# Attention's six gate products per step, issued in two pieces of three

**Trace summary.** One profiled execution on the slowest core, in us unless ns is written; L12 is line 12 of the kernel. 1 busy time (PEld: TensorE's weight loads), 2 busy tenths in 40 slices (PEclk: granted clock), 3 DMA queues, 4 the chain that ended last, 5 costly groups with the idle time before them and its releaser, 6 DMA issues.

```text
span 950.6 us, 13016 instructions
## 1 busy us (share of the span) xinstructions
PE 933.8 (98%) x4684; PEld 787.6 (83%) x4684; DVE 466.0 (49%) x876; ACT 405.2 (43%) x732; POOL 186.4 (20%) x179
## 2 busy tenths in 40 slices
PE   5999999999999999999999999999999999999997
PEld 5888888888888888888888889988888888888885
DVE  6358655462555555556567758132232232333345
ACT  5444245343566656666655355122222222322332
POOL 3333353344133424343410001000000000000000
PEclk9999999999999999999999999999999999999999
DMA  7222526222323232364246651122323323223222
GB/s 270 79 96 75 179 102 222 89 89 89 102 76 106 76 107 84 121 236 149 78 166 251 251 183 54 49 89 90 108 88 99 99 88 110 89 89 108 91 88 90
DMA packets 36557, 111.81 MB, mean 118 GB/s; under 512 B 4196, under 2 KB 6820, under 8 KB 35756
## 3 DMA queue, kind: packets, MB, share of 16 engines
q1 hardware_dynamic: 35820, 107.50, 33.5%
q10 hardware_dynamic: 688, 3.67, 1.3%
HBM read 97.30 MB, written 13.66 MB: 117 GB/s over the span
## 4 chain that ended last, share of the span: by engine, by line
PE 97%; DVE 1%; ACT 1%; DMA 0%; issue 0%; POOL 0%; DVEq 0%; ACTq 0%; POOLq 0%
PE bank L1671 27%; PE bank L1672 27%; PE bank L1673 27%; PE bank L686 3%; PE bank L678 2%; PE bank L703 2%; PE bank L701 1%; PE bank L677 1%; PE bank L1754 1%; PE bank L1705 1%; DMA xs<-x_in 0%; PE bank L1689 0%; DVE x L1647 0%; PE bank L1874 0%; PE bank L1932 0%; PE bank L617 0%
## 5 line engine op out<-in xcount | busy, mean ns | idle before, releaser
L1671 PE MATMUL bank<-h_hi,w_lo 128*128 128x512 f32 x664 | 262.5, 395 | 0.0
L1672 PE MATMUL bank<-h_lo,w_hi 128*128 128x512 f32 x664 | 258.8, 390 | 0.0
L1673 PE MATMUL bank<-h_hi,w_hi 128*128 128x512 f32 x664 | 258.8, 390 | 0.0
L944 ACT ACTIVATE w_hi<-w_raw 128x1024 fp32r<-128x1024 f32 (+1 forms) x85 | 89.5, 1053 | 146.5 <-PE bank L1673 146.0
L1673 PEld LDWEIGHTS bank<-h_hi,w_hi 128*128 128x128 f32 x664 | 124.7, 188 | 26.9
L1671 PEld LDWEIGHTS bank<-h_hi,w_lo 128*128 128x128 f32 x664 | 124.8, 188 | 25.2 <-issue 2.3
L1672 PEld LDWEIGHTS bank<-h_lo,w_hi 128*128 128x128 f32 x664 | 124.9, 188 | 22.8
L880 POOL TENSOR_TENSOR w_lo<-w_raw,w_hi 128x1024 fp32r<-128x1024 f32 x33 | 79.6, 2412 | 127.6 <-ACT w_hi L944 127.6
L1157 ACT ACTIVATE w_hi<-w_raw 128x1024 fp32r<-128x1024 f32 x36 | 38.2, 1062 | 152.3 <-PE bank L1673 152.3
L887 POOL TENSOR_TENSOR sc<-sc,ast 128x512 f32<-128x512 f32 (+1 forms) x96 | 66.2, 721 | 133.9 <-DVE ast L592 100.6
L570 DVE CUSTOM_DVE_ANT_0 sc<-bank,fullb 128x512 f32<-128x512 f32 (+1 forms) x96 | 47.0, 489 | 81.1 <-PE bank L678 79.3
(11 more groups left out here) (313 smaller groups left out, 1603.9 us busy)
## 6 DMA issues: line engine op xcount, KB each, us to landing
w_raw<-wpack SPq DMA_DIRECT2D x144, 512.0 KB, 3.3
gate_logits<-gl_out SPq DMA_DIRECT2D x24, 256.0 KB, 2.1
gl_in<-gate_logits SPq DMA_DIRECT2D x24, 256.0 KB, 5.3
near_bias<-near_bias ACTq DMA_DIRECT2D x1, 2880.0 KB, 14.0
xs<-x_in SPq DMA_DIRECT2D x4, 512.0 KB, 6.6
fullb<-near_bias SPq DMA_DIRECT2D x16, 128.0 KB, 2.4
ckx<-cks SPq DMA_DIRECT2D x16, 128.0 KB, 2.6
ob<-gla_out SPq DMA_DIRECT2D x2, 1024.0 KB, 6.4
```

The costliest lines, as they stand in the source:

```text
L944: sa.activation(split_weights(c)[0][:, 0:n], raw[:, s, 0:n], ACT.Copy).then_inc(w_hi, 1)
L1671: mm(out, ll, rh, start=start, stop=False, skip_group_check=True)
L1672: mm(out, lh, rl, start=False, stop=False, skip_group_check=True)
L1673: return mm(out, lh, rh, start=False, stop=stop, skip_group_check=True)
```

**Old kernel.**

| what | measured |
|---|---|
| median of 3 runs (lowest to highest) | 953.78 us (952.61 to 953.86) |
| the profiled execution: time, its span | 952.27 us, 950.6 us |
| TensorE products, busy over the span | 933.8 us (98%) |
| TensorE's share of the chain that ended last | 97% |
| stretch 300 to 350 us (attention): TensorE / VectorE / ScalarE / GpSimd busy | 50.00 / 28.75 / 32.64 / 20.42 of 50 us |
| granted TensorE clock in that stretch | 1.00 |
| TensorE's waits on other engines, whole program | 9.8 us at L1689, 0.8 us at L1754; none at attention's lines |

**Reference program.**

```python
h = rmsnorm(x, norm_mix_pre[layer])
(a_q, ..., c_q, c_k, c_v, mg) = jnp.split(h @ w_in[layer], split_points, axis=-1)
...
s_sel = jnp.einsum('bgrqd,bgqkd->bgrqk', qc, k_sel) + b_sel   # "s" passes; s_w: "w"; MoBA: "m"
p_sel = masked_softmax(s_sel, (d_sel >= 0)[:, :, None])
o_sel = jnp.einsum('bgrqk,bgqkd->bgrqd', p_sel.astype(v_sel.dtype), v_sel)
...
g = jax.nn.sigmoid(mg).reshape(b, s, N_BRANCHES, D_MODEL)
merged = g[:, :, 0] * (o_a @ w_branch_a) + g[:, :, 1] * (o_b @ w_branch_b) + g[:, :, 2] * (o_c @ w_branch_c)
```

**Change tried.** The body that issued two blocks (six products) at the end of a step becomes a function that issues one block (three products). It is called twice per step: between the score products and the transposes, and behind the value product. The waits of a gate tile, on its weights and on its bank, go with the first block of the tile. The number and the shapes of all products stay as they were.

```diff
+            def gate_part(u, k):
+                f, r = divmod(u, UNITS_PER_GATE)
+                c = C_GATE + f
+                if k == 0:
+                    te.wait_ge(w_hi, c + 1)
+                    lo_split(te, c)
+                    if f >= 2:
+                        te.wait_ge(gl_copied, f - 1)
+                last = three(gate_bank(f)[:, :], wh[:, c % 2, k * P:k * P + P], wl[:, c % 2, k * P:k * P + P],
+                             hh[:, k, :], hl[:, k, :], k == 0, k == KD - 1)
+                if k == KD - 1:
+                    last.then_inc(w_used, 1)
...
                     mm(score_bank(u)[:, 0:m], query(n)[:, cols], k1[:, 0:m], start=False, stop=True).then_inc(s_full, 1)
+                    gate_part(u, 2 * (u % UNITS_PER_GATE))
                 v = u - T_LAG
...
                 if u < len(UNITS):
-                    f, r = divmod(u, UNITS_PER_GATE)
-                    c = C_GATE + f
-                    if r == 0:
-                        te.wait_ge(w_hi, c + 1)
-                        lo_split(te, c)
-                        if f >= 2:
-                            te.wait_ge(gl_copied, f - 1)
-                    for k in (2 * r, 2 * r + 1):
-                        last = three(gate_bank(f)[:, :], wh[:, c % 2, k * P:k * P + P], wl[:, c % 2, k * P:k * P + P],
-                                     hh[:, k, :], hl[:, k, :], k == 0, k == KD - 1)
-                    if r == UNITS_PER_GATE - 1:
-                        last.then_inc(w_used, 1)
+                    gate_part(u, 2 * (u % UNITS_PER_GATE) + 1)
                 elif u < len(UNITS) + PV_LAG:
```

**Estimate beforehand.** The prediction took TensorE, always busy in attention, as the bound. A cost of 1.2 us behind narrow scores, less a little given back by transposes, was counted as 0.7 us, for 954.5 us, range 952.6 to 956.4.

**Outcome.** The kernel needs nearly the same time, 0.18% more.

| | before | after |
|---|---|---|
| median of 19 runs (lowest to highest) | 952.89 us (951.79 to 954.53) | 955.11 us (953.63 to 957.66) |
| ratio, 95% interval | | 1.0018 (1.0012 to 1.0024) |
| span of the profiled execution | 950.6 us | 952.8 us |
| TensorE products, busy over the span | 933.8 us | 935.4 us |
| start of the first to start of the last score product | 217.68 us | 219.17 us |

The kernel became slightly slower: by the ratio 0.18%, or 1.7 us, with an interval of 1.1 to 2.3 us; the two medians lie 2.2 us, or 0.23%, apart. Of the 2.2 us between the two profiled spans, 1.49 us lie in attention and 0.75 us in the branch products behind it.

A forecast was written before the change was run, and what follows sets the result against it.

The forecast's parts named there:

- No wait to fill: Attention, 300 to 350 us: TensorE products busy all 50.00 us, no waits listed; the change only alters succession.
- the later transposes: Softmax chain in attention: transposes end later and the value product starts later, a shift of about 0.7 us.
- the earlier need of a gate tile's weights: First block of a gate tile: asks about half a microsecond sooner; low part done over two microseconds before.
- The slack that the prediction named for ScalarE: Softmax chain in attention: ScalarE takes up a transpose more than about 0.7 us after it ends.
- The gate product behind a 128-column score: Attention's 128-column steps: 0.28 us to its successor instead of 0.23 us, 23 x 0.05 = 1.2 us.
- transposes that follow a gate product: Attention's steps with 128-column scores: these transposes get a little back, so 0.7 us is counted.
- Wider scores show no difference: Attention steps with scores wider than 128 columns: no difference in how products follow, no cost counted.
- The strongest way to the other side: Attention: alternating products hide weight loads, 0.03 us in 96 steps, 2.9 us, to 950.9 us; over 0.2% faster 0.09.

**Why the prediction was right in the outcome and too small in attention.**

**What made the kernel slower.** Attention runs in steps of four kinds, with score products of 512, 384, 256 and 128 columns in turn, and moving three of a step's six gate products forward made the gate products follow their neighbours less quickly. From the start of the first to the start of the last score product attention takes 219.17 us instead of 217.68 us, the same to 0.01 us in two traces of each kernel. Of these 1.49 us, 0.68 us lie in the steps with 256-column scores, 0.52 us in those with 128-column scores and 0.26 us in the other two kinds. They lie inside the interval of the measured ratio, 1.0018 (1.0012 to 1.0024), which is 1.7 us (1.1 to 2.3). The view of waits lists none there in either kernel, and most of the loss lies between gate products that wait on no semaphore in the program.

**The outcome, and some luck in it.** The forecast was no measurable change, 954.5 us in a range of 952.6 to 956.4. The kernel took 955.11 us, inside the range, and by the ratio it lies within 0.2%, though the interval is clear of 1 and reaches past 0.2%. Part of the closeness is luck: the forecast added 0.7 us to a median of 953.78 us from three runs, and 19 runs of the kernel before gave 952.89 us. As a change, 0.7 us stands against 1.7 us measured.

**No wait to fill: right.** The prediction took from the profile that TensorE was busy all the time in attention, had no wait there, and that moving three products could therefore only change how products follow each other. After the change the view lists no wait in attention either, so the later transposes and the earlier need of a gate tile's weights cost nothing that shows. The slack that the prediction named for ScalarE was in part used up: it took up the transposes 0.62 to 2.3 us after they ended before and 0.04 to 1.6 us after, the last steps left out. But the low part of the probabilities was ready at least 0.95 us before the value product that reads it, so TensorE did not feel it.

**The gate product behind a 128-column score: right in kind and in size.** The prediction priced it at 0.05 us a step from the pipeline's first steps, 1.2 us in all, and took off 0.5 us for transposes that follow a gate product. In the trace of after this gate product takes 0.287 us on average to its successor, where gate products behind one another in these steps took 0.231 us before, and the two transposes give 0.03 us back; a 128-column step became 0.025 us longer, 0.52 us together. With all score products widened to 512 columns the split cost nothing, 231.65 against 231.67 us, and the gate product behind the score took 0.231 us. A narrow product hides less of the next weight load: behind a 128-column score the load of the gate product, 0.19 us long, ends 0.13 us after that product's recorded start, and behind a 512-column product on average 0.04 us before it. The kernel before shows the same price in every step with 512-column scores, where a gate product follows a value product of 128 columns and takes 0.283 us to its successor. The Trainium skill, page "TensorE: Matmul & The Clock Gate", section "Back-to-back issue gap", says that in a stream of weight loads and products the spacing is set by both. The trace agrees, with 0.287 us behind 128 columns against 0.231 us.

**"Wider scores show no difference": the step that failed.** It nearly held for 512 and 384 columns, 0.26 us in 44 steps. It did not hold for 256 columns. In the kernel before, the six gate products of each such step ran at 0.2267 us each, in all 22 steps and in both traces; gate products that follow one another elsewhere in attention average 0.229 to 0.231 us. After the change the six average 0.2326 us, and a 256-column step takes 2.091 us instead of 2.060 us: 0.68 us, as much as the whole predicted cost. The prediction compared single distances at two digits, where 0.227 and 0.233 us both read 0.23, and did not sum a whole step.

**The 256-column steps pay for their surroundings.** With the split only in the 512- and 384-column steps, those stayed as long as before to 0.003 us, and the 256-column steps, in their old order, became 0.031 us longer each. With the split only in the 256- and 128-column steps, the 256-column steps lost the same 0.031 us. With the split only in the 128-column steps 13 of 22 kept the pace exactly, and the mean was 2.068 us. So this part is lost by the order of products in the steps ahead, or in the step itself, and not by the split as such. There is no sign that other engines set the pace: in the kernel before, gate products that follow one another average 0.229 us while ScalarE is busy and 0.231 us while it is idle, and 0.230 us either way for VectorE. No run tests this, nor the supply of instructions or the reads of TensorE from memory. What keeps the faster pace in some sequences and not in others stays open.

**The strongest way to the other side did not come about.** Alternating long and short products was to hide weight loads better in every step, 2.9 us. Only the transposes of the 128-column steps show a gain of the size named, 0.03 us a step.

**The rest of the first trace.** The trace of after also lost 0.75 us behind attention, where the branch products waited; in that trace ScalarE also waited longest for a read of the gate logits, 3.0 us. A second trace of the same kernel lost nothing there (107.56 us against 108.58 us from the last score product to the output stage), and a second trace of the kernel before showed such a wait (108.14 us against 107.83 us). It is scatter, and no part of the change.

**What to carry to other kernels.**

On an engine that never waits, moving work between neighbours can only change how they follow each other: add up a whole repeating unit by the starts of its instructions, to the nanosecond, and not single distances at two digits. Put wide products behind wide ones where possible: a 512-column product behind a 128-column one paid 0.055 us here for a weight load that was not hidden, while behind 256 or 384 columns it took 0.235 and 0.236 us, within 0.007 us of the usual distance. And before a difference between two traces is explained, take a second trace of each: one part here repeated to 0.01 us, the other vanished.

**What the runs showed of the hardware that was not expected.**

A stream of 128x128 fp32r products of 512 columns has two paces at the same granted clock of 1.00: 0.2267 us a product when undisturbed (as ahead of attention, from 176.16 to 181.15 us in the kernel before), and 0.229 to 0.232 us on average for several products behind a narrower one. The first pace can survive a burst of shorter products (256-column scores, one transpose, two value products of 384 columns), in all 22 steps of both traces of the kernel before, and be lost through another order of the steps ahead. The whole effect is 2%.

The sequence of TensorE in attention repeats from one trace to the other to 0.01 us in 218 us, while whole executions of the kernel before spread by 2.7 us (951.79 to 954.53 us). In these traces the scatter lies outside attention, and most of what lies ahead of it is the clock. Its two levels are 2.4 and 1.2 GHz. The view of stretches in the second trace of the kernel before (the stretch in us, each engine's busy time and instructions, and, third from the end, the granted clock):

```profile
185.00:188.60 3.60, 3.60 (x11) 2.79 (x11) 3.33 (x9) 0.00 (x0) 0.19 (x1) 0.53 0.46 146
```

The granted clock averages 0.53 there: it stood at the lower level for 3.4 us, behind 32 products of 64 columns that took 3.5 us. In the first trace the clock stayed at 1.00 behind the same products, and 17 products instead of 11 started in this stretch. The first score product of attention starts at 246.64 us in the first trace of before and at 248.23 us in the second; the two traces of after differ in the same way, 246.64 and 248.45 us. Among the 19 runs of after, the 12 with a mean granted clock of 0.998 or more have a median of 954.24 us and the 7 others 955.36 us. Why the clock fell in one execution and not in the next is not shown. Behind attention the two traces of after differ by another 1.0 us, with the wait of the branch products in one of them.
